# Differential attention on one core: the stage as a pipeline over all query tiles

## The diff under test

The five query tiles of the eight heads are numbered through, g = 0 to 39, and each engine has one order over all of them: scores of tile g+1 are issued ahead of the transposes of tile g, across heads too. Projection steps are dealt out by counts per tile (`counts`), partly for the head after the next.

- q, k and token-major values have two buffers each, by head; the rotation is done in place. The scale of the scores is applied when q is copied. The rotations of q and of k of the next head are issued behind tiles 0 and 2.
- ScalarE in place of VectorE copies q, k, v and the token-major values.
- The scores of both maps lie side by side in one range of 1536 columns (so one bank holds the end of one and the start of the other), and VectorE takes the maxima of both in one negated reduction.
- The weights are e0 + coef x e1 with coef = -lam x sum0 / sum1; the division by sum0 is left out. As the norm divides by the root mean square, the output is right if eps is scaled: mean square = (sum of squares + 128 x eps x sum0^2) / 128.
- The values product has the transposed weights as its stationary operand, so its output has queries on the partitions. Squares are summed per tile on ScalarE, and norm factors are five columns per head. The normalized output is transposed back in five transposes, with the gain applied as it is rounded.

```diff
-        dq, dk, dv_t, dv_tok = [df(n, U) for n in ("q", "k", "v_t", "v_tok")]
+        q2, k2 = [[df(f"{n}{j}", U) for j in range(2)] for n in ("q", "k")]
+        v2 = [df(f"v_tok{j}", U) for j in range(2)]
...
+        score_ps = psum[:, 1024:1024 + 2 * NK].rearrange("p (c k) -> p c k", c=2)
+        side_ps = acc[2][:, 512:1024]
@@ TensorE
+                    def scores_of(g):
...
+                        if g:
+                            pe.wait_ge(exp_done, 2 * g)
...
+                        if tile < 4:
+                            parts = ((m0, 0, 512, 256, past[:]), (m1, 1, 256, 256, k[:, 256:512]), (m0, 0, 0, 512, k[:, 0:512]),
+                                     (m1, 1, 512, 256, past[:]), (m1, 1, 0, 256, k[:, 0:256]))
...
+                            if i == 4:
+                                pe.wait_ge(shared_bank, g - g // 5 + 1)
...
+                    def output_turn(h):
+
+                        pe.wait_ge(on_ready, h + 1)
+                        pe.wait_ge(wt_ready, 5 * h + 7 if h + 1 < HEADS else 5 * HEADS)
+                        tokens(acc[3], o_n, 5).then_inc(on_turned, 1)
...
+                    steps(2 * KT)
+                    rotate(0, q2, 0)
+                    steps(KT // 2)
+                    rotate(0, k2, 1)
+                    steps(KT // 2)
+                    scores_of(0)
+                    values_turn(0)
+                    for h in range(HEADS):
+                        more = h + 1 < HEADS
+                        counts = [(5, 3), (4, 4), (2, 2), (2, 2), (2, 2)] if h == 0 else [(4, 2), (3, 3), (2, 2), (2, 2), (2, 2)]
+                        for tile in range(5):
+                            g = 5 * h + tile
+                            if g + 1 < 5 * HEADS:
+                                scores_of(g + 1)
+                            pe.wait_ge(w_ready, g + 1)
+                            if tile == 2 and h:
+                                pe.wait_ge(o_ready, hd + h)
+                            nkt = 6 if tile < 4 else 1
+                            tokens(acc[3], prob_w, nkt).then_inc(wt_done, 1)
+                            if tile == 4 and more:
+                                values_turn(h + 1)
                             if tile < 4:
+                                steps(counts[tile][0])
...
+                            if g:
+                                pe.wait_ge(o_copied, g)
+                            pe.wait_ge(wt_ready, g + 1)
...
+                                terms.append((prob_t[:, k * P:(k + 1) * P], vals))
+                            product(side_ps[:, 0:P], terms).then_inc(pv_done, 1)
+                            if tile == 1 and h:
+                                output_turn(h - 1)
+                            steps(counts[tile][1] + (counts[tile][0] if tile == 4 else 0))
+                            if tile in (0, 2) and more:
+                                rotate(h + 1, (q2, k2)[tile // 2], tile // 2)
+                    output_turn(HEADS - 1)
@@ ScalarE
+                        for tile in range(5):
+                            g = 5 * h + tile
+                            if more and tile in (2, 4):
+                                take(h + 1, tile // 2)
+                            turned_weights(g)
+                            if more and tile == 4:
+                                values(h + 1)
+                            if g + 1 < 5 * HEADS:
+                                exps(g + 1)
+                            if more and tile == 0:
+                                take(h + 1, 0)
+                            if tile == 0 and h:
+                                root(h - 1)
+                            square(g)
+                            if tile == 1 and h:
+                                high_o(h - 1)
+                            if more and tile in (0, 1, 3):
+                                ahead(n0 + 3 * (h + 1) + (tile + 1) // 2)
@@ VectorE
+                        V.tensor_reduce(neg_max, score_ps[:, :, 0:nk], AX.X, ALU.max, negate=True).then_inc(mx_ready, 1)
...
+                        V.scalar_tensor_tensor(out=prob_w[:, 0:nk], in0=prob[1][:, 0:nk], scalar=coef, in1=prob[0][:, 0:nk],
+                                               op0=ALU.mult, op1=ALU.add).then_inc(w_ready, 1)
...
+                            if g + 1 < 5 * HEADS:
+                                maxima(g + 1)
+                            if tile == 0 and h:
+                                mean_squares(h - 1)
+                            if tile == 1 and h:
+                                normalize(h - 1)
+                            if tile in (1, 3) and more:
+                                rope(h + 1, tile // 2)
+                            if tile > 1:
+                                keep(g)
+                            if g + 1 < 5 * HEADS:
+                                weights(g + 1)
+                            if tile <= 1:
+                                keep(g)
+                            if tile == 1 and h:
+                                low_turned(h - 1)
```

More of the change, by code:

```diff
@@ L666, in _ @@
[L666 to L697, removed]
@@ new lines, in _, with steps @@
+                    v_at = v_turns
+                    step = 0
+                    def steps(count):
+                        nonlocal step
+                        for _ in range(count):
+                            if step == 3 * KT * HEADS:
+                                return
+                            if step % (3 * KT) == 0 and step:
+                                pe.wait_ge(v_ready, v_at + step // (3 * KT))
+                            job_steps(n0, step, step + 1, 1, KT * split_norms[2 * layer])
+                            step += 1
@@ L912, in _, with take @@
                         act.dma_start(vc[h][:], dram["cache_v"][h]).then_inc(cache_landed[h], 16)
+                    def take(h, part):
+                        act.wait_ge(job_done, n0 + 3 * h + part + 1)
+                        if part == 1 and h >= 2:
+                            act.wait_ge(kv_stored[h % 2], 32 * (h // 2))
+                        dst = (q2[h % 2], k2[h % 2], dv_t)[part]
+                        nc.scalar.activation(dst[:], result[0], ACT.Copy, scale=SCALE if part == 0 else 1.0).then_inc(job_used, 1)
@@ L913, in _, with root, high_o @@
+                    def root(h):
+                        act.wait_ge(ms_ready, h + 1)
+                        nc.scalar.activation(u_rms, u_ms, ACT.Sqrt, scale=1 / P).then_inc(rms_ready, 1)
+                    def high_o(h):
+                        act.wait_ge(on_turned, h + 1)
+                        nc.scalar.activation(g_hi[:, h, :], acc[3][:, 0:T], ACT.Copy, scale=small[:, 6:7]).then_inc(o_rounded, 1)
                     for part in range(3):
                         ahead(n0 + part)
+                        take(0, part)
@@ L915, in _ @@
+                    exps(0)
+                    values(0)
                     for h in range(HEADS):
+                        more = h + 1 < HEADS
+                        act.wait_ge(job_used, n0 + 3 * h + 2)
                         act.wait_ge(v_ready, HEADS + h + 1)
[L917 to L919 removed]
@@ L993, in _ @@
             act.wait_ge(st_stored, 16 * HEADS)
-            act.wait_ge(kv_stored, 32 * HEADS)
+            for stored in kv_stored:
+                act.wait_ge(stored, 16 * HEADS)
         @block.vector
@@ new lines, in _ @@
+                    rope(0, 0)
+                    rope(0, 1)
+                    maxima(0)
+                    weights(0)
+                    for h in range(HEADS):
+                        more = h + 1 < HEADS
+                        for tile in range(5):
+                            g = 5 * h + tile
+                            if g + 1 < 5 * HEADS:
+                                maxima(g + 1)
+                            if tile == 0 and h:
+                                mean_squares(h - 1)
+                            if tile == 1 and h:
+                                normalize(h - 1)
+                            if tile in (1, 3) and more:
+                                rope(h + 1, tile // 2)
[7 more added lines that the diff above has]
+                                low_turned(h - 1)
```

233 lines of the change are left out of this document (129 added, 104 removed).

## The computation

```python
q, k, v = jnp.split(h @ p['diff_w_in'][j], 3, axis=-1)      # 8 heads, 2 maps of 64 channels; v has 128 per head
q, k = axial_rope(q), axial_rope(k)                          # latent tokens only
k = jnp.concatenate([cache_k, k], axis=1)                    # 256 cached keys and values, latent tokens only
p = softmax(einsum('bqhcd,bkhcd->bhcqk', q, k) * 64 ** -0.5)
w = p[:, :, 0] - lam * p[:, :, 1]
o = einsum('bhqk,bkhe->bqhe', w, v)
o = rms_norm(o, p['diff_subln'][j]) * (1.0 - lam_init)       # over the 128 channels of a head
y = o.reshape(bsz, n, D_MODEL) @ p['diff_w_out'][j]
```

## The kernel as it stood

| | us |
|---|---|
| median of 3 runs (3691.14 to 3700.28) | 3693.22 |
| profiled execution, its own time | 3694.32 |
| its span | 3692.5 |
| TensorE busy | 3258.1 (88%) |
| VectorE busy | 2079.1 (56%) |
| ScalarE busy | 999.5 (27%) |
| GpSimd busy | 846.1 (23%) |

### One profiled run, no edit

The page is one execution under the profiler, slowest core; times in us unless marked ns, Lnnn a source line. Parts: engine busy times, 40 slices in busy tenths (PEclk is TensorE's granted clock), DMA queues, the critical chain, the costliest instruction groups (busy, mean ns, idle before and its releaser), DMA issues.

```text
span 3692.5 us, 54495 instructions
## 1 busy us (share of the span) xinstructions
PE 3258.1 (88%) x23256; PEld 3042.0 (82%) x23256; DVE 2079.1 (56%) x3742; ACT 999.5 (27%) x1449; POOL 846.1 (23%) x388
## 2 busy tenths in 40 slices
PE   6899999899898788999996677668999998899998
PEld 5699989788888678999985566547999898799997
DVE  1485656466666517738535554553674763584863
ACT  2332322311121013323222222232332323332322
POOL 0132223211111022232331011102323232133332
PEclk9899999999999788999998888878999999899999
DMA  7233341211111013333221010001333323022121
GB/s 311 86 129 134 130 147 66 75 51 39 45 34 49 15 42 108 135 129 126 88 81 39 32 34 28 32 13 54 126 137 126 117 74 112 29 77 75 55 79 56
DMA packets 95713, 305.89 MB, mean 83 GB/s; under 512 B 11248, under 2 KB 19696, under 8 KB 94832
## 3 DMA queue, kind: packets, MB, share of 16 engines
q1 hardware_dynamic: 85104, 286.71, 22.0%
q10 hardware_dynamic: 10368, 15.70, 1.2%
HBM read 297.65 MB, written 4.72 MB: 82 GB/s over the span
## 4 chain that ended last, share of the span: by engine, by line
PE 79%; DVE 16%; ACT 2%; issue 1%; DMA 1%; SPq 0%; ACTq 0%; DVEq 0%
PE acc L412 52%; PE acc L429 10%; PE acc L395 3%; PE acc L441 3%; PE acc L484 2%; PE acc L616 2%; PE acc L617 2%; DVE hgrn_qf L1232 2%; PE acc L497 2%; DVE diff_prob L1336 1%; PE acc L474 1%; DVE ffn_sq L1049 1%; DVE ffn_rstd L1086 1%; DVE h_lo L1063 1%; DVE ffn_acc_v L1399 1%
## 5 line engine op out<-in xcount | busy, mean ns | idle before, releaser
L387 POOL TENSOR_TENSOR w_lo<-w_raw,w_hi 128x1024 fp32r<-128x1024 f32 (+2 forms) x384 | 845.9, 2209 | 2809.2 <-ACT w_hi L750 2809.2
L412 PE MATMUL acc<-h_hi,w_hi 128*128 128x320 f32 x2816 | 891.7, 317 | 48.0 <-DVE h_lo L1063 48.0
L412 PE MATMUL acc<-h_lo,w_hi 128*128 128x320 f32 x2816 | 877.0, 311 | 0.0
L412 PE MATMUL acc<-h_hi,w_lo 128*128 128x320 f32 x2816 | 876.8, 311 | 0.0
L1399 DVE SCALAR_TENSOR_TENSOR ffn_acc_v<-acc,ffn_conv,ffn_acc_v 128x441 f32<-128x441 f32 (+3 forms) x880 | 540.8, 615 | 99.5 <-ACT ffn_acc_v L975 99.5
L750 ACT ACTIVATE w_hi<-w_raw 128x1024 fp32r<-128x1024 f32 (+2 forms) x384 | 368.9, 965 | 822.0 <-DMA w_raw<-in_wall 394.3
L412 PEld LDWEIGHTS acc<-h_hi,w_hi 128*128 128x128 f32 x2816 | 534.2, 190 | 61.0 <-issue 30.6
L1399 DVE SCALAR_TENSOR_TENSOR ffn_acc_a<-acc,ffn_conv,ffn_acc_a 128x441 f32<-128x441 f32 (+3 forms) x880 | 541.9, 616 | 64.8 <-ACT ffn_acc_a L975 55.3
L412 PE MATMUL acc<-g_hi,w_hi 128*128 128x320 f32 x1664 | 524.2, 315 | 30.7 <-DVE g_lo L1096 16.5
L412 PEld LDWEIGHTS acc<-h_lo,w_hi 128*128 128x128 f32 x2816 | 535.5, 190 | 0.0
L412 PEld LDWEIGHTS acc<-h_hi,w_lo 128*128 128x128 f32 x2816 | 534.6, 190 | 0.0
(11 more groups left out here) (184 smaller groups left out, 3668.2 us busy)
## 6 DMA issues: line engine op xcount, KB each, us to landing
w_raw<-in_wall SPq DMA_DIRECT2D x288, 512.0 KB, 4.0
mod_late<-in_wall SPq DMA_DIRECT2D x152, 512.0 KB, 3.3
mod_early<-in_wall SPq DMA_DIRECT2D x40, 512.0 KB, 11.3
w_raw<-in_wall SPq DMA_DIRECT2D x64, 256.0 KB, 2.9
w_raw<-in_wall SPq DMA_DIRECT2D x32, 384.0 KB, 3.0
box<-box_in ACTq DMA_DIRECT2D x2, 3008.0 KB, 16.5
x<-in_x SPq DMA_DIRECT2D x1, 2560.0 KB, 18.8
out_y<-pool_h SPq DMA_DIRECT2D x8, 320.0 KB, 2.9
```

The source lines that it names most:

```text
L387: nc.gpsimd.tensor_tensor(w_lo[j][:, 0:used], w_raw[j][:, 0:used], w_hi[j][:, 0:used].bitcast(F32), ALU.subtract).then_inc(lo_done, 1)
L412: mm = nc.tensor.matmul(result[j][:, c0:c1], w, h, start=(k == 0 and u == 0), stop=(k == nk - 1 and u == 2))
```

## Expected

The attention stage was taken as bound by a round trip between engines, not by an engine. Terms from 1961.97 summed to an output projection at 2305.4 instead of 2492.86, 187.5 us less: 3506, range 3490 to 3575.

## On the chip

Faster: a run takes 4.8% less time than it did.

The changed kernel takes 3519.44 us (median of 4 runs, 3513.34 to 3521.50), the kernel before 3693.14 beside it: ratio 0.9524 [0.9506, 0.9541], 174 us less. Forecast were 3506, with 3490 to 3575 as the range and 3495 to 3535 for the likeliest case alone. The profiled execution took 3521.5, its span 3519.7.

What follows compares the result with a forecast made beforehand.

Steps and rivals of the forecast that it cites:

- the likeliest case: Whole kernel: the forecast with the change working as described, 3495 to 3535 us, chance 0.64.
- second job to the end of the first exponentials: Attention stage before the first head: projection jobs, rotations, scores and bare maxima and exponentials, 23.8 us from 1961.97 to 1985.8.
- first head: First attention head: 40.9 plus four extra steps, a copy wait and lower clock, less output transposes: 45.9 us.
- five heads: The five middle heads behind the first, each 40.9 us of TensorE work and waiting: 204.5 us, ending at 2236.2.
- seventh head: Seventh head: 33.9 us for four tiles, 5.5 for a last tile without projection steps, ending at 2275.6.
- last head: Last head, without projection steps: three tiles at 5.94 us (17.8), the fourth 4.4, the last 1.0, ending at 2298.8.
- output: Behind the last head: copy, square, norm operations, table load, transposes, rounding and remainder, 6.6 us, ending at 2305.4.
- TensorE's work per head: Middle head: nearly the same TensorE work in another order, five tiles summing to 40.9 us against 65.
- The cover: Attention tiles: other engines' results are ready 0.5 to 3 us before TensorE asks, thinnest in tiles 1 and 2.
- Rival 1: Attention weight tiles: GpSimd subtractions meet VectorE operations, 2.1 us in each of 24 tiles, 50 us: 3557, chance 0.08.
- Rivals 2 to 4: Attention stage: cover too thin, 3567, chance 0.19; loop closed within a tile, 3694, 0.04; 1.2 GHz throughout, 3797, 0.03.
- rival 3: Attention heads: one wait closes the loop within a tile, a head stays about 65 us, 3694, chance 0.04.

## Afterwards

### Why the prediction was right

The mechanism held, and its sum came within 14.7 us of the profiled execution (3506.8 against 3521.5). Of these, 7.7 lie ahead of the stage, where no instruction was changed; inside the stage the sum is off by 7.0, one term by 8.7. By its own terms:

| term | forecast | measured | off |
|---|---|---|---|
| ahead of the stage | as before | 7.7 later | +7.7 |
| second job to the end of the first exponentials | ends at 1985.8 | 1994.7, with those 7.7 | +1.2 |
| first head | 45.9 | 45.9 | 0.0 |
| five heads | 204.5 | 202.5 | -2.0 |
| seventh head | 39.4 | 38.9 | -0.5 |
| last head | 23.2 | 31.9 | +8.7 |
| output | 6.6 | 6.2 | -0.4 |

- *TensorE's work per head.* Summing the written order gave 40.9; it is 40.50. Scores were taken at 1.56 and are 1.50, so the wait inside the shared bank costs nothing that shows; the bound of 2.6 (halves in series) falls.
- *The cover.* Forecast 0.5 to 3 us, thinnest in tiles 1 and 2. It holds everywhere, and the 3.3 us put into tile 1 show how thin: 0.2 us of waiting became 3.4. That no copy lies on the path holds on ScalarE, but for the 0.6 of the token-major values, which was counted; on VectorE the copies would (1.67 a head).
- *Rival 1.* In the heads of the new order the meetings are gone (220 ns, 1.02 us at most); one is left ahead of the first head, where the rotation's last operation took 2.79 us in place of 0.69 (1982.70) beside projection steps. Provoked, they cost at most 1.6 us a head, not 6.3, and a rounding on ScalarE is in the 1.6.
- *Rivals 2 to 4.* No wait a tile, a head of 40.5, a clock of 1.00 in the heads: all three fall. Without the look-ahead by a tile the heads come to 56 to 57 us, so rival 3 had the right mechanism for another kernel.
- *The mis-sized term: the last head.* From the second tile's scores to the last kept output the prediction had three rounds of 5.94, 4.4 and 1.0, or 23.2; it is 31.9 (2282.01 to 2313.91). The 5.94 were taken from the middle of the last head of the kernel before. From the same scores to the same output that head took 31.2 us itself, as its chain of waits shows (start us, us, what):

```profile
2450.25 2.08 PE acc L660 x4
...
2455.56 2.94 PE acc L395 x12
...
2475.17 2.94 PE acc L395 x12
...
2481.13 0.30 DVE ffn_hf L1345
```

At its two ends a values product takes 2.94, in the middle of the stage 1.35; the granted clock is 0.58 and 0.57 there (2453.8 to 2459.8, 2471.7 to 2478.0), and 1.00 in the two rounds between. So the step that was mis-sized is the carry-over: two good rounds stood for a whole head, and the lower clock at its ends was left out. The changed kernel's rounds are 6.53, 6.47 and 8.49 (scores at 2282.01, 2288.54, 2295.01, 2303.50), with 10.4 behind them, and its chain shows the same and two things more:

```profile
2291.78 1.28 ACT L1000
2293.08 1.88 ACT diff_prob L1000 x4
...
2295.44 1.02 DVE diff_prob_w L1437
...
2297.81 0.90 DVE g_lo L1463
...
2298.84 0.86 PE acc L515 x6
2299.72 0.82 ACT diff_prob_t L1009
...
2300.67 2.91 PE acc L413 x12
...
2304.26 1.03 DVE diff_prob_w L1437
...
2305.33 1.56 PE acc L515 x6
```

The head norm of the head before now runs inside the last head: behind its root the exponentials reload their table (1.28 at 2291.78), and its remainder (`g_lo`) is late for the transposes of tile 2, which stand 2.27 us for it. The clock is the same story as before: the product takes 2.91, a steady one 1.34, the transposes 1.56 in place of 0.81. The reload (1.1) and the clock are shown by experiments: with steps in the last head the same product takes 1.57, first matmul to last, and 2.90 without. The remainder's wait is read from the rows and was not taken away. The prediction worked out the norm's steps for a middle head, where TensorE's steps cover them, and did not ask what covers them where there are no steps.

### What to carry to other kernels

When a stage is bound by a round trip between engines, first order the work so that every answer is asked for a tile before it is needed, across the outer loop's boundary too; removing a single cost ahead of that gave back only its own length here. Then look at the ends of the pipeline by themselves, and carry a time over from the old kernel only from end to end, not from its best rounds: what is free in a full round is bare in the last one, and work that needs nothing of that round (here the next product's first steps) fills it and holds the clock.

### What the runs showed of the hardware

- Two sets of scores on the two 64-row halves of TensorE run beside each other: 1536 columns in 1.50 us, with one half's last part waiting for the other's. One full-height product of 512 columns takes 0.86, so three in a row would take 2.6.
- A VectorE operation of one column, 0.22 us alone, takes up to 1.38 beside a GpSimd subtraction: in the row shown it ends 0.01 us behind the subtraction. How long it takes follows from when GpSimd started, not from its own size.
- A short wait of TensorE costs more than its length. After 3.78 us without a matmul its scores take 0.79 in place of 0.48, and its granted clock in that head falls from 1.00 to 0.93; a wait of 3.4 in place of 0.2 makes a head 4.8 to 6.1 us longer.
